# Weight pieces of a decoder layer loaded in pairs, in plain row order

## The chip, the cores and the metric

The kernel runs on the 8 cores of one Trainium2 chip. Each core has its own engines (PE for matmuls, DVE for element-wise work, ACT for activations and copies, POOL, and SP, which here only issues transfers) and 16 DMA engines that bring data from the chip's memory into the core's on-chip memory of 128 partitions. The metric is the device time of the slowest core, in microseconds; lower is better.

## What is computed

One layer of a hybrid decoder for a prompt of 256 positions and 8 sample sequences of 8 positions. All weights are float32. Cut to the matrix products, which are what the kernel streams its weights for:

```python
h = rmsnorm(x, g_mix_pre)
p = h @ w_in                       # 2048 x 4352
ya = pool_mixer(p[..., :o1], ...)  # causal pooling, small maps
yb = short_conv_mixer(...)         # gated convolution over 3 positions
yc = sgu_mixer(...)                # gating within chunks of 128 positions
mix = concatenate([ya, yb, yc]) @ w_out        # 2048 x 2048
x = x + rmsnorm(mix, g_mix_post)
a = rmsnorm(x, g_ffn_pre) @ ffn_up             # 2048 x 11264
gate, val = split(a, 2)
f = (gelu(conv3(gate) + ffn_conv_b) * val) @ ffn_down   # 5632 x 2048
y = x + rmsnorm(f, g_ffn_post)
```

The outputs are y for the prompt and the samples, and the last rows that the next step needs of each mixer.

## The kernel before

The positions are shared out: each core computes 33 prompt positions (plus 2 before them) and one sample sequence. So every core needs every weight, and reads all of them once, each from its own input tensors.

**Pieces.** The four weight matrices are cut by the host into 182 pieces of 1 MB, each 128 partitions x 2048 float32 (8 KB a partition): w_in is pieces 0 to 33, w_out 34 to 49, ffn_up 50 to 137, ffn_down 138 to 181. A piece goes through a chain with one stage per engine:

- SP issues its load (`load`, lines 307 to 312) into slot p % 8 of `raw`, a ring of RAW = 8 slots. From piece 8 on it first waits until `lo_done` says that DVE is done with piece p - 8 (line 310).
- ACT (`split` of the scalar block, line 619) waits for the landing and copies the piece, rounded to the matmul's format, into `w_hi`, a ring of HI = 4 slots.
- DVE (`split` of the vector block, line 856) subtracts: `w_lo` = `raw` - `w_hi`, a ring of LO = 3 slots, and counts `lo_done` up.
- PE (`halves`, lines 358 and 359) multiplies with both halves and counts `piece_used` up, which frees the slots of `w_hi` and `w_lo`.

Between these, ACT and DVE do the norms, gates and convolutions of the layer; PE turns tiles.

**Landing.** Each of the 8 slots has a semaphore `landed`, which the 16 DMA engines raise by 16 in all for each load.

**Order in the source.** The host (`apart`) stores a piece's 128 rows in 4 groups (GROUP = 4): stored row 32 b + a is partition 4 a + b. `interleaved` reads them back in that pattern, so that partition 0 takes stored row 0, partition 1 stored row 32, partition 2 stored row 64, partition 3 stored row 96, partition 4 stored row 1.

**Order of issue.** All loads are issued by SP in the order of the pieces. Pieces 0 to 8, then a few small inputs, pieces 9 to 19, one more small input, and from piece 20 on nothing but pieces. The last five (FINE = 177 and on) come in halves and quarters, with rows of 4 KB and 2 KB, so that the end of the chain is short. Then the output is stored.

Of the kernel before, what the change touches and what calls it, by code (L numbers as in the profile page):

```python
# [28 lines left out]
P = 128  # L29
# [30 lines left out]
PIECE = KQ * C  # L60
# [12 lines left out]
P_OUT = IN_CHUNKS * KQ + 2  # L73
P_UP = P_OUT + ND * KQ
P_DOWN = P_UP + 2 * NU * KQ
PIECES = P_DOWN + ND * NU
# [5 lines left out]
HC = C // 2  # L82
NB = ND + 1
RAW, HI, LO = 8, 4, 3
GROUP = 4


V_PRE, V_FFN, V_NORM = 0, KD, 2 * KD
# [16 lines left out]
def build():  # L105
    nc = bass.Bass("TRN2", target_bir_lowering=False)

    def given(name, shape):
        return nc.dram_tensor(name, shape, F32, kind="ExternalInput").ap()
# [1 line left out]
    def result(name, shape):  # L111
        return nc.dram_tensor(name, shape, F32, kind="ExternalOutput").ap()

    w_in = given("w_in", [P_OUT, P, PIECE])
    w_out = given("w_out", [P_UP - P_OUT, P, PIECE])
    w_up = given("w_up", [P_DOWN - P_UP, P, PIECE])
    w_down = given("w_down", [PIECES - P_DOWN, P, PIECE])
    x_t = given("x_t", [P, KD * NM])
    xx_t = given("xx_t", [P, KD * NX])
    vecs_d = given("vecs", [P, V_ALL])  # L120
# [17 lines left out]
    def weights(p):  # L138
        for src, first in ((w_down, P_DOWN), (w_up, P_UP), (w_out, P_OUT), (w_in, 0)):
            if p >= first:  # L140
                return src[p - first]

    def interleaved(p):

        return weights(p).rearrange("(j g) c -> g j c", j=GROUP)


    at = {}
# [16 lines left out]
    def sb(name, shape, where=None, plus=0, dt=F32):  # L165
        return nc.alloc_sbuf_tensor_at(name, shape, dt, offset=at[where or name] + 32 * -(-plus // 8))

    raw = sb("raw", [P, RAW, PIECE])
# [57 lines left out]
    with ExitStack() as ctx:  # L226
        def sem(name):
            return ctx.enter_context(nc.semaphore(name))
# [4 lines left out]
        landed = [sem(f"landed{i}") for i in range(RAW)]  # L233
        part_landed = [sem(f"part_landed{i}") for i in range(len(PARTS))]
        hi_done, lo_done, piece_used = sem("hi_done"), sem("lo_done"), sem("piece_used")
# [43 lines left out]
        def part_cols(part):  # L279

            a, n = PARTS[part]
            return slice(a * C, (a + n) * C)
# [22 lines left out]
        @block.sync  # L305
        def _(sp):
            def load(p):

                if p >= RAW:
                    sp.wait_ge(lo_done, p - RAW + 1)  # L310
                sp.dma_start(raw[:, p % RAW, :],
                             interleaved(p)).then_inc(landed[p % RAW], 16)

            sp.dma_start(xt[:, :, :].rearrange("p k t -> p (k t)"), x_t).then_inc(xt_in, 16)
            sp.dma_start(vecs[:, :], vecs_d).then_inc(vecs_in, 16)
            for p in range(2):
                load(p)
            sp.dma_start(xxt[:, :, :].rearrange("p k t -> p (k t)"), xx_t).then_inc(xxt_in, 16)
            load(2)
            sp.dma_start(consts[0:NX, 0:K_Z], consts_d[0:NX, 0:K_Z]).then_inc(consts_in, 16)  # L320
            sp.dma_start(consts[0:SR, K_Z:K_ALL], consts_d[0:SR, K_Z:K_ALL]).then_inc(consts_in, 16)
            for p in range(3, 9):
                load(p)

            sp.wait_ge(x_summed, 1)
            sp.dma_start(p_sb[NM:NM + PH, X0:X0 + POOL_W], pool_hist).then_inc(pool_hist_in, 16)
            sp.dma_start(ws[0:LOW, 0, :, :].rearrange("p h q -> p (h q)"), ws_d[0:LOW, :]).then_inc(ws_in, 16)
            sp.dma_start(ws[0:NX, 1, :, :].rearrange("p h q -> p (h q)"), ws_d[LOW:LOW + NX, :]).then_inc(ws_in, 16)
            sp.dma_start(bias_row[:, :], bias_d).then_inc(bias_in, 16)
            sp.dma_start(norm_rows[32:MR, :], sgu_norm.to_broadcast([MR - 32, SGU_W])).then_inc(norm_in, 16)  # L330
            for p in range(9, 20):
                load(p)

            sp.wait_ge(early_lo, 2)
            sp.dma_start(z_sb[NM:NM + CH, :], conv_hist).then_inc(conv_hist_in, 16)
            for p in range(20, FINE):
                load(p)
            for p in range(FINE, PIECES):
                sp.wait_ge(lo_done, p - RAW + 1)
                for part in PARTS_OF[p - FINE]:  # L340
                    o = part_cols(part)
                    sp.dma_start(raw[:, p % RAW, o],
                                 interleaved(p)[:, :, o]).then_inc(part_landed[part], 16)
            for n in range(ND):
                sp.wait_ge(y_done, n + 1)
                sp.dma_start(y_out[:, n * C:(n + 1) * C], f_sum[:, n * C:(n + 1) * C]).then_inc(y_stored, 16)
            sp.wait_ge(y_stored, 16 * ND)
            sp.wait_ge(stored, 16 * 3)
            sp.wait_ge(xa_stored, 16 * 3)
# [261 lines left out]
        def _(act):  # L611
            def split(first, last):

                for p in range(first, last + 1):
                    act.wait_ge(landed[p % RAW], 16 * (p // RAW + 1))

                    if p >= HI:
                        act.wait_ge(piece_used, p - HI + 1)
                    act.activation(w_hi[:, p % HI, :], raw[:, p % RAW, :], ACT.Copy).then_inc(hi_done, 1)  # L619
# [18 lines left out]
            act.wait_ge(gained, 1)  # L638
            act.activation(a1[:, :, 0:NM], xg[:, :, :], ACT.Copy).then_inc(early_hi, 1)
            split(0, 1)  # L640
            root(M_X, 1, SM, 1)
            act.wait_ge(xxt_in, 16)
            act.activation(sq_x[:, :, :], xxt[:, :, :], ACT.Square).then_inc(x_squared, 1)
            split(2, 2)
            act.wait_ge(gained, 2)
            act.activation(ax_hi[:, :, :], xxt[:, :, :], ACT.Copy).then_inc(early_hi, 1)
# [26 lines left out]
            for n in range(ND):  # L673
                split(n + 3, n + 3)
                x_rows(n)
# [711 lines left out]
```

## Time and profile before

| What | Value |
|---|---|
| Time, median of 2 runs | 600.21 us (599.05 to 601.37) |
| The profiled execution, its own time | 599.62 us |
| Its span, slowest core (core 5) | 598.0 us |
| Spans of the 8 cores | 595.2 to 598.0 us |
| DVE busy | 487.9 us (82%) |
| PE busy | 457.0 us (76%) |
| ACT busy | 404.6 us (68%) |
| Read from memory by a core | 192.85 MB |

The table's busy times are those of the slowest core. An engine's busy time is a union over its instructions; DMA engines are told apart from it and shown as the mean busy share of the core's 16. The span runs from the first to the last instruction; the time contains a little more around it.

### The profile page before, as it was taken

How to read it: one execution, taken by the hardware profiler on the slowest of the kernel's cores; microseconds unless marked ns; L12 is line 12 of the kernel's file. 1: busy time of each engine (PE TensorE's matmuls, PEld its weight loads, DVE VectorE, ACT ScalarE, POOL GpSimd, SP SyncE). 2: the span in 40 equal slices, each digit the busy share in tenths (PEclk: the TensorE clock that was granted, in tenths of full speed). 3: DMA queues.
4: the chain of work that ended last, by engine and by line, in shares of the span. 5: the costliest groups of instructions: out<-in, count | busy, mean ns of one | idle time of the engine just before them, and what ended most of it. 6: DMA issues, size and time to landing. Idle time of an engine off the chain costs nothing.

```text
span 598.0 us, 6739 instructions; the slowest of 8 cores (595.2 to 598.0 us)
## 1 busy us (share of the span) xinstructions
PE 457.0 (76%) x2012; PEld 326.7 (55%) x2012; DVE 487.9 (82%) x465; ACT 404.6 (68%) x320; POOL 10.9 (2%) x28
## 2 busy tenths in 40 slices
PE   4799989887774977977768787697876877676774
PEld 4577757664443655654545455465654544344573
DVE  2776797998789999898888888889887877787886
ACT  4765785766786778666667676666766676576763
POOL 2020000100000000000000000000000000000000
PEclk9899987899996989899899898988989999989998
DMA  8999999999999999999999999999999999999991
GB/s 229 323 340 326 337 334 341 335 309 345 325 342 334 338 333 339 336 335 333 339 334 338 330 340 333 345 336 337 334 343 338 336 338 338 317 345 340 330 293 49
DMA packets 28999, 193.87 MB, mean 324 GB/s; under 512 B 3576, under 2 KB 3849, under 8 KB 6308
## 3 DMA queue, kind: packets, MB, share of 16 engines
q1 hardware_dynamic: 28660, 193.24, 96.6%
q8 instruction: 17, 0.28, 0.2%
q0 software_dynamic: 304, 0.21, 0.1%
q14 instruction: 18, 0.15, 0.1%
HBM read 192.85 MB, written 0.58 MB: 323 GB/s over the span
## 4 chain that ended last, share of the span: by engine, by line
DMA 50%; PE 18%; DVE 14%; ACT 9%; issue 7%; SPq 1%; DVEq 0%; ACTq 0%
DMA raw<-w_up 24%; DMA raw<-w_down 17%; DVE w_lo L856 11%; ACT w_hi L619 8%; DMA raw<-w_out 7%; PE acc L358 6%; PE acc L359 6%; DMA raw<-w_in 3%; DVE gate_y L1110 1%; PE acc L395 1%; PE acc L393 1%; PE acc L394 1%; DVE gate_y L1108 1%; PE tp L358 1%; PE tp L450 0%
## 5 line engine op out<-in xcount | busy, mean ns | idle before, releaser
L856 DVE TENSOR_TENSOR w_lo<-raw,w_hi 128x2048 fp32r<-128x2048 f32 x177 | 402.1, 2289 | 87.7 <-ACT w_hi L619 64.1
L619 ACT ACTIVATE w_hi<-raw 128x2048 fp32r<-128x2048 f32 x177 | 336.7, 1912 | 139.1 <-DMA raw<-w_up 56.4
L358 PE MATMUL acc<-w_hi,mix 128*112 128x512 f32 x416 | 178.4, 429 | 68.4 <-DVE w_lo L856 67.4
L359 PE MATMUL acc<-w_lo,mix 128*112 128x512 f32 x416 | 172.3, 414 | 0.0
L358 PEld LDWEIGHTS acc<-w_hi,mix 128*112 128x112 f32 x416 | 77.3, 186 | 116.9 <-issue 95.7
L358 PE MATMUL acc<-w_hi,h_st 128*112 128x512 f32 (+1 forms) x176 | 66.1, 385 | 35.1 <-DVE w_lo L856 34.4
L359 PEld LDWEIGHTS acc<-w_lo,mix 128*112 128x112 f32 x416 | 77.8, 187 | 21.0
L358 PE MATMUL acc<-w_hi,a 128*122 128x512 f32 (+1 forms) x144 | 60.5, 424 | 9.6 <-DVE w_lo L856 9.2
L359 PE MATMUL acc<-w_lo,h_st 128*112 128x512 f32 (+1 forms) x176 | 63.5, 370 | 0.0
L358 PEld LDWEIGHTS acc<-w_hi,h_st 128*112 128x112 f32 x176 | 31.1, 177 | 56.0 <-issue 49.9
L359 PE MATMUL acc<-w_lo,a 128*122 128x512 f32 (+1 forms) x144 | 59.1, 414 | 0.0
L358 PEld LDWEIGHTS acc<-w_hi,a 128*122 128x122 f32 x144 | 29.1, 202 | 19.5 <-issue 13.3
L359 PEld LDWEIGHTS acc<-w_lo,h_st 128*112 128x112 f32 x176 | 31.3, 178 | 5.8
L359 PEld LDWEIGHTS acc<-w_lo,a 128*122 128x122 f32 x144 | 29.1, 202 | 5.6
L1110 DVE SCALAR_TENSOR_TENSOR gate_y<-tp,vecs_sb,gate_y 128x43 f32<-128x43 f32 x88 | 17.0, 256 | 2.3
L773 ACT ACTIVATE gate_sb<-acc,small 112x512 f32<-112x512 f32 x11 | 7.6, 687 | 15.4 <-PE acc L359 13.3
L365 PE MATMUL tp<-ones,sq_m 128*122 128x1 f32 x32 | 6.7, 345 | 8.8 <-ACT sq_m L637 8.8
L865 DVE TENSOR_TENSOR w_lo<-raw,w_hi 128x512 fp32r<-128x512 f32 (+1 forms) x14 | 12.0, 915 | 1.5 <-ACT w_hi L632 1.5
L632 ACT ACTIVATE w_hi<-raw 128x512 fp32r<-128x512 f32 (+1 forms) x14 | 10.7, 808 | 3.4 <-DMA raw<-w_down 3.4
L358 PE MATMUL tp<-w_hi,h_st 128*112 128x256 f32 x44 | 11.5, 295 | 2.0 <-DVE w_lo L865 2.0
L548 PEld LDWEIGHTS tp<-consts_sb,val_sb 112*128 112x128 f32 x88 | 11.5, 191 | 1.1
L539 PEld LDWEIGHTS tp<-consts_sb,gate_sb 112*128 112x128 f32 x88 | 11.5, 191 | 1.1
(146 smaller groups left out, 282.7 us busy)
## 6 DMA issues: line engine op xcount, KB each, us to landing
raw<-w_up SPq DMA_DIRECT2D x88, 1024.0 KB, 19.9
raw<-w_down SPq DMA_DIRECT2D x39, 1024.0 KB, 20.4
raw<-w_in SPq DMA_DIRECT2D x34, 1024.0 KB, 17.0
raw<-w_out SPq DMA_DIRECT2D x16, 1024.0 KB, 19.3
raw<-w_down SPq DMA_DIRECT2D x6, 512.0 KB, 19.0
raw<-w_down SPq DMA_DIRECT2D x8, 256.0 KB, 15.6
xxt<-xx_t SPq DMA_DIRECT2D x1, 640.0 KB, 14.1
xt<-x_t SPq DMA_DIRECT2D x1, 464.0 KB, 4.4
```

The source lines that it names most:

```text
L358: pe.matmul(bank, lhs, hi, start=first, stop=False)
L359: return pe.matmul(bank, lhs, lo, start=False, stop=last)
L365: ins = pe.matmul(tp[0][0:SM, 0:1], sq_m[:, k, :], ones[:, 0:1], start=k == 0, stop=k == KD - 1)
L393: pe.matmul(bank, ax_hi[:, k, :], hi, start=first, stop=False)
L539: ins = pe.matmul(tp[c % 2][:, j * NZ:(j + 1) * NZ], gate_sb[0:SR, c % 2, j * P:(j + 1) * P], consts[0:SR, K_Z:K_Z + NZ], start=True, stop ...
L548: ins = pe.matmul(tp[2 + c % 2][:, j * NR:(j + 1) * NR], val_sb[0:SR, c % 2, j * P:(j + 1) * P], consts[0:SR, K_SUM:K_SUM + NR], start=Tru ...
L619: act.activation(w_hi[:, p % HI, :], raw[:, p % RAW, :], ACT.Copy).then_inc(hi_done, 1)
L632: act.activation(w_hi[:, p % HI, o], raw[:, p % RAW, o], ACT.Copy).then_inc(hi_done, 1)
L773: act.activation(gate_sb[0:SR, c % 2, :], acc[up_bank(c, 0)][0:SR, :], ACT.Copy, scale=small[0:SR, S_R2:S_R2 + 1]).then_inc(gate_out, 1)
L856: dve.tensor_tensor(w_lo[:, p % LO, :], raw[:, p % RAW, :], w_hi[:, p % HI, :].bitcast(F32), ALU.subtract).then_inc(lo_done, 1)
L865: dve.tensor_tensor(w_lo[:, p % LO, o], raw[:, p % RAW, o], w_hi[:, p % HI, o].bitcast(F32), ALU.subtract).then_inc(lo_done, 1)
L1110: ins = dve.scalar_tensor_tensor(out=y, in0=zi, scalar=wi, in1=y, op0=ALU.mult, op1=ALU.add)
```

## The change

Pieces 20 to 175 (PAIRED to UNPAIRED - 1) are loaded two per transfer. A pair (p, p + 1), p even, fills two neighbouring slots of `raw`, and its transfer is 128 rows of 16 KB: partition by partition, 8 KB of piece p and 8 KB of piece p + 1. The host stores a pair's rows in the order of the partitions (PAIR_GROUP = 1). SP waits for `lo_done` of the second slot's last piece, issues once, and raises the semaphore of the first slot; ACT waits on that one for both pieces. Pieces 0 to 19 and 176 to 181 keep their transfers and the 4 row groups. The weight tensors get another shape, two pieces to a row; nothing else changes, neither the arithmetic nor the slots.

```diff
--- before.py
+++ after.py
@@ -82,7 +82,8 @@
 HC = C // 2
 NB = ND + 1
 RAW, HI, LO = 8, 4, 3
-GROUP = 4
+GROUP, PAIR_GROUP = 4, 1
+PAIRED, UNPAIRED = 20, (PIECES - 5) // 2 * 2
 
 
 V_PRE, V_FFN, V_NORM = 0, KD, 2 * KD
@@ -111,10 +112,10 @@
     def result(name, shape):
         return nc.dram_tensor(name, shape, F32, kind="ExternalOutput").ap()
 
-    w_in = given("w_in", [P_OUT, P, PIECE])
-    w_out = given("w_out", [P_UP - P_OUT, P, PIECE])
-    w_up = given("w_up", [P_DOWN - P_UP, P, PIECE])
-    w_down = given("w_down", [PIECES - P_DOWN, P, PIECE])
+    w_in = given("w_in", [P_OUT // 2, 2 * P * PIECE])
+    w_out = given("w_out", [(P_UP - P_OUT) // 2, 2 * P * PIECE])
+    w_up = given("w_up", [(P_DOWN - P_UP) // 2, 2 * P * PIECE])
+    w_down = given("w_down", [(PIECES - P_DOWN) // 2, 2 * P * PIECE])
     x_t = given("x_t", [P, KD * NM])
     xx_t = given("xx_t", [P, KD * NX])
     vecs_d = given("vecs", [P, V_ALL])
@@ -138,11 +139,18 @@
     def weights(p):
         for src, first in ((w_down, P_DOWN), (w_up, P_UP), (w_out, P_OUT), (w_in, 0)):
             if p >= first:
-                return src[p - first]
+                return src[(p - first) // 2]
 
     def interleaved(p):
 
-        return weights(p).rearrange("(j g) c -> g j c", j=GROUP)
+        return weights(p).rearrange("(h j g c) -> h g j c", h=2, j=GROUP, c=PIECE)[p % 2]
+
+    def interleaved_pair(p):
+
+        return weights(p).rearrange("(j g c) -> g j c", j=PAIR_GROUP, c=2 * PIECE)
+
+    def paired(p):
+        return PAIRED <= p < UNPAIRED
 
 
     at = {}
@@ -306,6 +314,12 @@
         def _(sp):
             def load(p):
 
+                if paired(p):
+                    if p % 2 == 0:
+                        sp.wait_ge(lo_done, p + 1 - RAW + 1)
+                        sp.dma_start(raw[:, p % RAW:p % RAW + 2, :].rearrange("p s c -> p (s c)"),
+                                     interleaved_pair(p)).then_inc(landed[p % RAW], 16)
+                    return
                 if p >= RAW:
                     sp.wait_ge(lo_done, p - RAW + 1)
                 sp.dma_start(raw[:, p % RAW, :],
@@ -612,7 +626,8 @@
             def split(first, last):
 
                 for p in range(first, last + 1):
-                    act.wait_ge(landed[p % RAW], 16 * (p // RAW + 1))
+                    first_of = p - p % 2 if paired(p) else p
+                    act.wait_ge(landed[first_of % RAW], 16 * (first_of // RAW + 1))
 
                     if p >= HI:
                         act.wait_ge(piece_used, p - HI + 1)
@@ -1321,11 +1336,20 @@
     narrow = ffn_down[0][:, wide:].reshape(NF, P, 2, HC).transpose(2, 0, 1, 3).reshape(NU, 2 * KQ, P, HC)
     wdown_p = np.concatenate([pieces(ffn_down[0][:, :wide], KQ, C).reshape(-1, P, PIECE),
                               narrow.transpose(0, 2, 1, 3).reshape(NU, P, PIECE)])
-    def apart(w):
-
-        return np.ascontiguousarray(w.reshape(-1, P // GROUP, GROUP, PIECE).transpose(0, 2, 1, 3).reshape(-1, P, PIECE))
-
-    shared = {"w_in": apart(win_p), "w_out": apart(wout_p), "w_up": apart(wup_p), "w_down": apart(wdown_p),
+    def apart(w, first):
+
+        out = np.empty((len(w) // 2, 2 * P * PIECE), np.float32)
+        for i in range(len(out)):
+            if PAIRED <= first + 2 * i < UNPAIRED:
+                rows = w[2 * i:2 * i + 2].transpose(1, 0, 2).reshape(P // PAIR_GROUP, PAIR_GROUP, 2 * PIECE)
+                out[i] = rows.transpose(1, 0, 2).reshape(-1)
+            else:
+                rows = w[2 * i:2 * i + 2].reshape(2, P // GROUP, GROUP, PIECE)
+                out[i] = rows.transpose(0, 2, 1, 3).reshape(-1)
+        return out
+
+    shared = {"w_in": apart(win_p, 0), "w_out": apart(wout_p, P_OUT), "w_up": apart(wup_p, P_UP),
+              "w_down": apart(wdown_p, P_DOWN),
               "g_mix_post": np.ascontiguousarray(g_mix_post), "g_ffn_post": np.ascontiguousarray(g_ffn_post),
               "sgu_norm": np.ascontiguousarray(sgu_norm)}
```

## Rows read from the trace of the kernel before

**Rows 1.** The page: first line, 40 slices, DMA queues.
```profile
span 598.0 us, 6739 instructions; the slowest of 8 cores (595.2 to 598.0 us)
...
DMA  8999999999999999999999999999999999999991
GB/s 229 323 340 326 337 334 341 335 309 345 325 342 334 338 333 339 336 335 333 339 334 338 330 340 333 345 336 337 334 343 338 336 338 338 317 345 340 330 293 49
DMA packets 28999, 193.87 MB, mean 324 GB/s; under 512 B 3576, under 2 KB 3849, under 8 KB 6308
...
q1 hardware_dynamic: 28660, 193.24, 96.6%
```

**Rows 2.** Windows of core 5, steady part (columns in its second line).
```profile
core 5 of [0, 1, 2, 3, 4, 5, 6, 7], span 598.0 us
core 5: us, PE busy (x) PEld busy (x) DVE busy (x) ACT busy (x) POOL busy (x), PEclk, DMA share, GB/s
191.00:196.00 5.00, 5.00 (x19) 3.72 (x18) 4.39 (x7) 4.73 (x11) 0.00 (x0) 0.78 0.98 330
196.00:201.00 5.00, 4.76 (x22) 3.21 (x21) 4.90 (x6) 3.77 (x4) 0.00 (x0) 1.00 1.01 344
200.00:300.00 100.00, 79.27 (x339) 56.55 (x338) 89.15 (x99) 70.62 (x51) 0.00 (x0) 0.95 1.00 336
240.00:560.00 320.00, 240.77 (x986) 165.34 (x985) 265.31 (x253) 215.60 (x151) 0.58 (x1) 0.95 1.00 337
300.00:400.00 100.00, 75.56 (x318) 53.87 (x316) 84.42 (x96) 67.50 (x48) 0.00 (x0) 0.93 1.00 337
400.00:500.00 100.00, 76.71 (x313) 51.20 (x312) 84.00 (x84) 69.32 (x53) 0.58 (x1) 0.97 1.00 337
```

**Rows 3.** Chain of waits, 304 to 333 us: start us, us, what.
```profile
304.21 1.92 ACT w_hi L619
...
306.29 2.30 DVE w_lo L856
...
308.66 19.98 DMA raw<-w_up
...
328.78 1.92 ACT w_hi L619
...
330.86 2.30 DVE w_lo L856
...
333.23 20.57 DMA raw<-w_up
```

**Rows 4.** Line 311, the loads: issues, who waited, issue to landing.
```profile
L311 SPq DMA_DIRECT2D raw<-w_up x88: 534/535/536, 153.9 to 426.8; - x88
...
  ACT w_hi L619: 118.0, 111
...
DMA to landing us min/median/max: 9.1/20.0/28.4
```

**Rows 5.** Waits of the SP queue: total us, times, longest us.
```profile
SPq L310 <- DVE w_lo L856: 436.1, 169, 9.4
```

**Rows 6.** Windows of core 5, short stretches (columns as above).
```profile
7.20:12.50 5.30, 3.70 (x18) 3.73 (x19) 2.35 (x2) 3.71 (x4) 1.91 (x4) 1.00 1.01 301
12.90:16.50 3.60, 3.47 (x15) 3.31 (x16) 2.45 (x2) 0.81 (x2) 0.00 (x0) 1.00 1.01 317
375.00:380.00 5.00, 4.22 (x22) 3.08 (x22) 4.31 (x3) 3.04 (x3) 0.00 (x0) 1.00 1.02 362
530.00:531.00 1.00, 1.00 (x4) 0.75 (x3) 1.00 (x1) 0.78 (x3) 0.00 (x0) 0.50 1.08 426
563.50:573.00 9.50, 6.85 (x55) 6.28 (x54) 8.03 (x5) 7.02 (x6) 0.00 (x0) 1.00 0.98 304
```

**Rows 7.** Windows of core 7: tail and steady part.
```profile
563.50:573.00 9.50, 6.00 (x47) 5.40 (x46) 6.82 (x4) 6.15 (x5) 0.00 (x0) 1.00 0.99 281
240.00:560.00 320.00, 244.04 (x1000) 168.78 (x1000) 267.14 (x255) 216.35 (x153) 0.58 (x1) 0.94 1.00 337
```

**Rows 8.** Timeline of DVE, 180 to 193 us: start, us, instruction.
```profile
180.73 2.28 DVE L856 TENSOR_TENSOR w_lo<-raw,w_hi 128x2048 fp32r<-128x2048 f32 x1
...
190.69 2.28 DVE L856 TENSOR_TENSOR w_lo<-raw,w_hi 128x2048 fp32r<-128x2048 f32 x1
```

**Rows 9.** Timeline of DVE in the tail (idle time before in brackets).
```profile
569.28 2.29 DVE L856 TENSOR_TENSOR w_lo<-raw,w_hi 128x2048 fp32r<-128x2048 f32 x1 [0.71 <-ACT w_hi L619]
572.33 2.29 DVE L856 TENSOR_TENSOR w_lo<-raw,w_hi 128x2048 fp32r<-128x2048 f32 x1 [0.76 <-ACT w_hi L619]
...
579.99 1.23 DVE L865 TENSOR_TENSOR w_lo<-raw,w_hi 128x1024 fp32r<-128x1024 f32 x1 [0.50 <-ACT w_hi L632]
582.20 1.23 DVE L865 TENSOR_TENSOR w_lo<-raw,w_hi 128x1024 fp32r<-128x1024 f32 x1 [0.98 <-ACT w_hi L632]
```

## The prediction

> **What bounds the kernel now.** I read the page's slices first, then the windows, then the chain of waits, and last the waits of the SP queue. In the slices and the queue line [rows 1] the reader is to see that the 16 DMA engines are busy nearly all of the time: q1, which carries the weights, holds 96.6% of 16 engines' span, and only the first slice and the last are below nine tenths. No compute engine comes near that. The windows make it exact [rows 2]: over 240 to 560 us, a stretch of nothing but whole pieces, the DMA share is 1.00 at 337 GB/s, while DVE, the busiest engine, works 265.31 of 320 us (83%), ACT 215.60 and PE 240.77. So no pause between transfers is left to take away there, and the pace is the rate at which busy DMA engines move rows: a piece of 1.0486 MB takes 1.0486/337 = 3.11 us.
>
> The chain [rows 3] seems to tell something else: DMA 20 us, ACT 1.92, DVE 2.30, and again DMA 20 us. Read it as a ring of eight slots. A slot is issued, its transfer stands 20 us behind the six before it (6 x 3.11 = 18.7), is split in 1.92 + 2.30 us, and is issued again; 8 pieces x 3.11 = 24.9 us is the length of that loop. The 20 us are queueing, not latency: the shortest transfer from issue to landing took 9.1 us, and the median is 20.0 [rows 4]. ACT waits for a landing 111 times, 118.0 us in all [rows 4]. Hence the SP queue's 436.1 us of waits on DVE [rows 5] cost nothing as long as transfers stand in line, and compute waits for the weights. A change to compute would be worth nothing here; a change of the rate would be worth nearly all of itself.
>
> **The change, part by part.** Pieces 20 to 175 are 156 of the 182: 156 x 1.0486 = 163.6 MB, at 337 GB/s 485.4 us. Everything else (start, pieces 176 to 181, the end) stays as it is.
>
> *Fewer issues and completions.* 78 DMA issues of 535 ns [rows 4] leave the SP queue, 42 us. They lie under SP's waits for DVE [rows 5], so they are worth 0, from either side, because SP waits for a slot, not for its own time. For completions the same holds as far as they occupy DMA engines, which goes into the rate.
>
> *Rows of 16 KB in place of 8 KB.* This is the term that decides, and no row of before has a 16 KB row of weights. With 8 KB rows, 16 engines at 337 GB/s take 16 x 8192 B / 337 = 389 ns for a row. For a price per row I look at other lengths. In the tail, 563.5 to 573 us, what arrives is mostly halves of pieces, in rows of 4 KB: 304 GB/s on core 5 [rows 6], 281 on core 7 [rows 7], so 216 to 233 ns per row. By core 5 a row costs 2 x 216 - 389 = 42 ns beside its bytes; a 16 KB row would take 2 x 389 - 42 = 735 ns, which is 356 GB/s. That is the upper end of the gain: 163.6/356 = 459.5 us, 25.9 us less. The other end is nothing: at the start, rows of 5 KB ran at 317 GB/s (12.9 to 16.5 us) right behind rows of 8 KB at 301 (7.2 to 12.5) [rows 6], where a price per row would have made the short rows the slower ones. The engines can also do more than 337 with the rows they have: 426 GB/s over 530 to 531 us at a share of 1.08 (394 for a share of 1.00), and 362 at 1.02 (355) over 375 to 380 [rows 6]. So a good part of the 389 ns is time in which an engine waits for something outside it, and whether that comes per row or per byte the trace doesn't say. Since one stretch shows the price and the other denies it, I take the middle, 346 GB/s: 163.6/346 = 472.8 us, **12.6 us less**.
>
> *Plain order.* Before, the partitions 4a to 4a+3 of a piece come from stored rows 32 apart (256 KB), and the partitions 4, 8, 12, ... from neighbouring rows. After, 2 MB are read as they lie, so that partitions four apart lie 64 KB apart. No row of before shows whole pieces in another order. Bounds from the nearest rows: no loss (337 stays), and 301 GB/s, the slowest whole pieces ran, when all transfers had just begun together [rows 6]; that would be 163.6/301 = 543.5 us, 58 us more. I take 0: in the steady stretch windows hundreds of us apart give the same 336 or 337, on core 5 as on core 7 [rows 2, 7], which looks like an average over collisions rather than one lucky order. 301 is the far end, 337 the nearer row, because the pair stretch is steady too.
>
> *Two slots at a time.* A pair is issued only when DVE has split the second piece of the pair that held its slots (line 310's count goes up by one), and both pieces land together. From a landing that takes 2.08 us to DVE's start and twice 2.30 [rows 3], 6.7 us. In a loop of 24.9 us, 18.2 remain from issue to landing, and without the pair's own 6.2 there are 12.0 us of work ahead of it in line; now it is 20.0 - 3.1 = 16.9. These 12 us are the cover. Where compute is latest, DVE's splits end at 183.0 and at 193.0 us [rows 8], and SP waits 9.4 us, its longest, 6.8 more than its mean of 436.1/169 = 2.6 [rows 5]. Of the cover 5.2 us remain there, or 2.9 if a second piece has to be split after the delay. Now nothing is lost at that place: the windows of 191 to 201 us have shares of 0.98 and 1.01 [rows 2]. But a transfer is as late as its slowest engine, and the fast engines run dry earlier. Bounds: 0, and one pair's time, 6 us, for engines that stop and start again. I take **+2 us**. If that cover were gone in every turn of the ring, each pair would add up to 2.3 us, 78 x 2.3 = 180 us; the share of 1.00 over 320 us and a DVE with 17% to spare speak against it [rows 2].
>
> *The seam at the end.* Piece 174 now lands with 175, some 3.1 us later than alone, and DVE has two splits to do at once. DVE idles 0.71, 0.76, 0.50 and 0.98 us there before its next steps [rows 9], 2.95 us that absorb most of this. Bounds 0 and 3.1; I take **+1 us**. At the other seam (piece 20 waits for its mate) transfers are in line, so 0.
>
> *Sum.* -12.6 + 2 + 1 = -9.6 us. The profiled execution took 599.62 us (span 598.0), 0.6 below the median of 600.21: 599.6 - 9.6 = **590.0 us**.
>
> **The rivals.** *The full price of a row is saved* (for: the 4 KB tail; against: the 5 KB start). At 356 GB/s: 599.6 - 25.9 + 3 = 577 us.
>
> *Nothing is gained* because the memory sets 337 GB/s however it is asked. For it: all eight cores end within 595.2 to 598.0 us [rows 1], cores 5 and 7 move the same 337 over 240 to 560 us [rows 2, 7], while an engine's own pace is higher (394). Against it: 4 KB rows get less. Time: 599.6 + 3 = 603 us. The Trainium skill (HBM Reference, Specifications) puts a core's share at about 358 GB/s when both cores of a pair stream; by that estimate 163.6/358 = 457 us would be the floor of the stretch, and the trace, at 337, neither reaches it nor shows what holds it off. A row cut into 8 KB packets again, so that the change isn't what it says, would end in this case too.
>
> *The plain order collides*, the rival on the slower side. Place: the memory side of pieces 20 to 175. Engines that start together with equal strides would ask the same part of the memory at once, as at the start, where whole pieces ran at 301. Halfway, at 319 GB/s: 163.6/319 = 512.9, so 27.5 + 3 more, 630 us. It decides (2%, 12 us) from 163.6/(485.4 + 12 - 3), below 331 GB/s. The Trainium skill (DMA: Bandwidth & Descriptors, The descriptor swizzle) gives each engine the partitions in fours; by that the engines would read neighbouring 8 KB rows before and rows 64 KB apart after, which no view of before shows.
>
> *The ring runs dry* after all: 180 us at worst as worked out above; a tenth of it is 18 us, 610 to 620 us.
>
> **How the numbers follow.** Forecast, 341 to 351 GB/s, 583 to 597 us: 0.36. Full price, over 351, below 583: 0.17. Nothing, 331 to 341, 597 to 612: 0.27. Collision: 0.17; dry ring: 0.03. About 2% is what a measurement of this kernel can tell from no change: 588.2 to 612.2 us. Faster is the full price and the forecast from 347 GB/s on, 0.17 + 0.4 x 0.36 = 0.31; slower the last two, 0.20; within 2% the rest, 0.49. The range reaches from the full price (576) into the collision (616), with 0.05 left out below and 0.15 above; the forecast's own is 583 to 597.
>
> **What would show it.** The windows over 240 to 560 us: DMA share 1.00 and 346 GB/s (right), 356, 337 or below 331 for the rivals. Packets [rows 1]: 9,984 fewer rows and 1,248 fewer completions, some 17,800 in place of 28,999, if a 16 KB row stays whole. A dry ring shows as a share clearly below 1.00, a collision as a low rate at a share of 1.00. Issue to landing should stay about 20 us and more for a pair, and DVE's idle time before w_lo should fall with the rate. Wrong is the prediction if the rate is below 337 at full share (order) or the share falls (slots).

## The result, and the profile after

The changed kernel takes 605.0 us (median of 11 runs, 602.69 to 607.68) beside 600.62 us before: ratio 1.0073, 95% interval 1.0054 to 1.0092. It is slower, by 4.4 us, where 9.6 us less were forecast; 0.7% is inside the 2% that the prediction counted as no change, but clear of the scatter of the runs. The profiled execution took 605.68 us, with a span of 604.1 us on its slowest core.

The page after: first line, slices, queues [rows 1].

```profile
span 604.1 us, 6583 instructions; the slowest of 8 cores (595.4 to 604.1 us)
...
DMA  8999999999999899999999999999999999999981
GB/s 237 325 331 329 335 340 330 337 329 335 333 332 341 278 310 327 336 324 344 338 332 341 334 342 338 343 338 345 337 337 343 337 343 331 332 336 332 322 250 31
DMA packets 17766, 193.86 MB, mean 321 GB/s; under 512 B 2328, under 2 KB 2601, under 8 KB 5060
...
q1 hardware_dynamic: 17428, 193.24, 96.3%
```

The rows stayed whole, as worked out: 17,766 packets. The DMA digits are as high as before but for one 8, at 196 to 211 us, and q1 holds 96.3% of a longer span. In the GB/s line most slices are as before or a little better, but two, at 278 and 310, stand out. They lie at 196 to 227 us. The windows of the slowest core, core 4, and of core 5, which was shown before [rows 2], narrow it down (columns: PE, PEld, DVE, ACT, POOL busy, granted clock, DMA share, GB/s). Core 4 after:

```profile
180.00:220.00 40.00, 27.51 (x114) 19.84 (x114) 37.50 (x58) 31.35 (x37) 0.49 (x1) 0.83 0.94 304
195.00:205.00 10.00, 10.00 (x35) 7.16 (x35) 9.27 (x12) 8.61 (x13) 0.00 (x0) 0.78 0.82 280
198.00:199.00 1.00, 1.00 (x3) 0.68 (x3) 0.67 (x2) 1.00 (x3) 0.00 (x0) 0.50 0.72 262
199.00:200.00 1.00, 1.00 (x5) 0.70 (x4) 1.00 (x1) 1.00 (x2) 0.00 (x0) 0.75 0.40 172
200.00:201.00 1.00, 1.00 (x6) 0.79 (x5) 0.92 (x3) 0.67 (x3) 0.00 (x0) 1.00 0.23 82
205.00:215.00 10.00, 9.16 (x44) 6.71 (x43) 9.38 (x6) 7.93 (x6) 0.00 (x0) 1.00 0.99 288
240.00:560.00 320.00, 245.63 (x969) 170.40 (x969) 261.83 (x263) 210.42 (x152) 0.58 (x1) 0.91 1.00 337
```

Core 5 after:

```profile
196.00:201.00 5.00, 4.95 (x21) 3.46 (x19) 4.28 (x10) 4.82 (x9) 0.00 (x0) 0.93 0.76 280
240.00:560.00 320.00, 243.48 (x972) 168.22 (x971) 262.74 (x261) 211.03 (x153) 0.58 (x1) 0.93 1.00 338
```

For comparison core 4 of the kernel before, in the stretch that wasn't shown:

```profile
180.00:220.00 40.00, 27.84 (x114) 19.84 (x115) 37.51 (x56) 31.00 (x36) 0.49 (x1) 0.84 0.99 336
195.00:205.00 10.00, 9.45 (x40) 6.24 (x39) 9.28 (x9) 7.82 (x7) 0.00 (x0) 1.00 1.00 334
205.00:215.00 10.00, 8.04 (x39) 5.74 (x37) 9.61 (x18) 8.82 (x6) 0.00 (x0) 1.00 1.00 343
```

Two readings. Over 240 to 560 us, where 346 GB/s were forecast, the rate is 337 and 338 at a share of 1.00: long rows in plain order brought next to nothing. Over 180 to 220 us the share falls to 0.94 on core 4 and the rate from 336 to 304 GB/s; within it, 195 to 205 us has a share of 0.82. That stretch, called the dip from here on, loses 40 x (336 - 304)/336 = 3.8 us; the other cores have it too (291 to 318 GB/s on the eight, shares of 0.90 to 0.96). It has two parts. DMA engines without work are 40 x (1 - 0.94) = 2.4 us of it; the rest is a slow restart: over 205 to 215 us they are busy again (0.99), but at 288 GB/s where the kernel before had 343. What slows the restart was not traced.

The chain [rows 3] in the steady part, the loads' line [rows 4] and the SP queue's waits [rows 5], all after, on core 4:

```profile
321.75 1.92 ACT w_hi L634
...
323.84 1.92 DVE w_lo L871
326.05 2.30 DVE w_lo L871
...
328.40 18.62 DMA raw<-w_up
```

```profile
L320 SPq DMA_DIRECT2D raw<-w_up x44: 327/328/328, 160.2 to 435.1; - x44
...
DMA to landing us min/median/max: 10.8/18.1/20.4
```

```profile
SPq L319 <- DVE w_lo L871: 465.5, 78, 13.5
```

A pair's loop is a split of two pieces (1.92 us of ACT and two splits of DVE, of the first of which the chain counts 1.92) and 18 to 19 us of standing in line; the median from issue to landing is 18.1 us, where 18.2 were worked out (the prediction's list of signs said some 20 and more for a pair; that sign missed). SP's mean wait is 465.5/78 = 6.0 us, its longest 13.5. Around the dip and in the tail, DVE's timeline after, on core 4 (rows 8 and 9 are core 5's):

```profile
184.68 2.28 DVE L871 TENSOR_TENSOR w_lo<-raw,w_hi 128x2048 fp32r<-128x2048 f32 x1
...
194.63 2.28 DVE L871 TENSOR_TENSOR w_lo<-raw,w_hi 128x2048 fp32r<-128x2048 f32 x1
```

```profile
563.70 4.50 DVE L871 TENSOR_TENSOR w_lo<-raw,w_hi 128x2048 fp32r<-128x2048 f32 x2 [2.16 <-ACT w_hi L634]
569.89 2.29 DVE L871 TENSOR_TENSOR w_lo<-raw,w_hi 128x2048 fp32r<-128x2048 f32 x1 [1.69 <-ACT w_hi L634]
...
575.62 6.70 DVE L871 TENSOR_TENSOR w_lo<-raw,w_hi 128x2048 fp32r<-128x2048 f32 x3
582.23 4.62 DVE L880 TENSOR_TENSOR w_lo<-raw,w_hi 128x1024 fp32r<-128x1024 f32 x4
...
587.11 2.35 DVE L880 TENSOR_TENSOR w_lo<-raw,w_hi 128x1024 fp32r<-128x1024 f32 x2
```

Here DVE's split that ended at 186.96 was followed by one that ended at 196.91: 9.95 us apart, as before (183.0 and 193.0), so compute's delay itself has not grown. In the tail DVE idles 2.16 and 1.69 us before the first pieces of two pairs, and from 575.62 on it works through the loads that are left without a gap, where it idled four times before.

### The profile page after: what moved, and what is told of

The parts are those of the page before. It is cut to its first block, busy times and chain, and to the rows that moved or that the text cites. A ratio compares the mean times of both kernels' runs of the same rounds, so it can differ in the third digit from the quotient of the medians.

```text
span 604.1 us, 6583 instructions; the slowest of 8 cores (595.4 to 604.1 us)
## 1 busy us (share of the span) xinstructions
PE 467.6 (77%) x2012; PEld 336.5 (56%) x2012; DVE 484.8 (80%) x465; ACT 399.6 (66%) x320; POOL 11.0 (2%) x28
## 2 busy tenths in 40 slices
DMA packets 17766, 193.86 MB, mean 321 GB/s; under 512 B 2328, under 2 KB 2601, under 8 KB 5060
## 3 DMA queue, kind: packets, MB, share of 16 engines
q1 hardware_dynamic: 17428, 193.24, 96.3%
## 4 chain that ended last, share of the span: by engine, by line
DMA 45%; DVE 19%; PE 18%; issue 9%; ACT 7%; SPq 1%; DVEq 1%; ACTq 0%
DMA raw<-w_up 21%; DMA raw<-w_down 15%; DVE w_lo L871 14%; ACT w_hi L634 6%; PE acc L372 6%; DMA raw<-w_out 6%; PE acc L373 6%; DMA raw<-w_in 3%; DVE gate_y L1125 1%; PE acc L409 1%; PE acc L407 1%; PE acc L408 1%; DVE gate_y L1123 1%; PE tp L372 0%; DVE f_sum L1031 0%
## 5 line engine op out<-in xcount | busy, mean ns | idle before, releaser
L634 ACT ACTIVATE w_hi<-raw 128x2048 fp32r<-128x2048 f32 x177 | 332.2, 1907 | 149.8 <-DMA raw<-w_up 60.4
L372 PE MATMUL acc<-w_hi,mix 128*112 128x512 f32 x416 | 183.8, 442 | 67.0 <-DVE w_lo L871 64.5
L373 PE MATMUL acc<-w_lo,mix 128*112 128x512 f32 x416 | 177.4, 427 | 0.0
L372 PEld LDWEIGHTS acc<-w_hi,mix 128*112 128x112 f32 x416 | 80.7, 194 | 114.5 <-issue 90.9
L373 PEld LDWEIGHTS acc<-w_lo,mix 128*112 128x112 f32 x416 | 81.0, 195 | 23.1
L372 PE MATMUL acc<-w_hi,h_st 128*112 128x512 f32 (+1 forms) x176 | 68.6, 399 | 29.8 <-DVE w_lo L871 28.6
L373 PE MATMUL acc<-w_lo,h_st 128*112 128x512 f32 (+1 forms) x176 | 66.2, 386 | 0.0
L372 PEld LDWEIGHTS acc<-w_hi,h_st 128*112 128x112 f32 x176 | 32.7, 186 | 49.7 <-issue 42.7
L1123 DVE TENSOR_SCALAR gate_y<-tp,vecs_sb 128x43 f32<-128x43 f32 x44 | 11.0, 315 | 0.0
## 6 DMA issues: line engine op xcount, KB each, us to landing
raw<-w_up SPq DMA_DIRECT2D x44, 2048.0 KB, 18.1
raw<-w_out SPq DMA_DIRECT2D x8, 2048.0 KB, 18.1
```

What stands on the lines that cost most here:

```text
L372: pe.matmul(bank, lhs, hi, start=first, stop=False)
L373: return pe.matmul(bank, lhs, lo, start=False, stop=last)
L1123: ins = dve.tensor_scalar(y, zi, wi, vec(V_FBIAS + KQ * c + j, 1), ALU.mult, ALU.add)
```

## The experiments

Twelve kernels were run, in three sets, each beside the kernel before on the same chip. They take the change apart into its three parts: long rows, order, two slots at a time. The expectations weigh two theories. Theory A: the memory gives about 337 GB/s however it is asked, and the whole loss is the dip, where the ring runs dry. Theory B: long rows do raise the rate, and plain order gives the gain back. For each run, the rows of two windows on its slowest core are shown: 180 to 220 us and 240 to 560 us, columns as above.

### The coarse ring alone

*e4*: the kernel before with its own 1 MB transfers, issued under the pair's wait, and ACT waiting for both landings.

```diff
+                if PAIRED <= p < UNPAIRED:
+                    if p % 2 == 0:
+                        sp.wait_ge(lo_done, p + 1 - RAW + 1)
-                if p >= RAW:
+                elif p >= RAW:
...
                     act.wait_ge(landed[p % RAW], 16 * (p // RAW + 1))
+                    if PAIRED <= p < UNPAIRED and p % 2 == 0:
+                        act.wait_ge(landed[(p + 1) % RAW], 16 * ((p + 1) // RAW + 1))
```

> The kernel before with its own transfers (1 MB, 8 KB rows, 4 groups), but pieces 20 to 175 issued two at a time under the pair's wait, and ACT waiting for both landings. Only the coarser ring is left of the change. Theory A: the dip of 180 to 220 us is there (share 0.90 to 0.96, some 4 us lost), time 603 to 606 us. If the loss comes from the transfers themselves (2 MB, 16 KB rows, order): 599 to 601 us.

Measured: 604.05 us, ratio 1.0060 (1.0039 to 1.0081). The windows, on core 4:

```profile
180.00:220.00 40.00, 27.48 (x116) 19.45 (x115) 37.51 (x57) 30.83 (x37) 0.49 (x1) 0.87 0.92 296
240.00:560.00 320.00, 242.56 (x965) 167.54 (x966) 260.53 (x255) 209.48 (x152) 0.58 (x1) 0.93 1.00 336
```

The dip is there, with nothing else of the change in the kernel, as theory A had it; the restart is slow here too, 271 to 295 GB/s on the eight cores over 205 to 215 us. *e12* keeps that rule for pieces 44 to 71 alone:

```diff
-PAIRED, UNPAIRED = 20, 176
+PAIRED, UNPAIRED = 44, 72
```

> The kernel before, its own transfers, with the pair's wait and joint landing for pieces 44 to 71 alone. If the coarse ring loses only where compute is latest: the dip is there (share 0.90 to 0.97), time 602 to 605 us, as with the rule on all 156 pieces (604.05). If it loses along the whole way as well: 599.5 to 601.5 us.

Measured: 603.86 us, ratio 1.0072 (1.0051 to 1.0093). On core 6:

```profile
180.00:220.00 40.00, 26.62 (x114) 18.60 (x113) 37.21 (x57) 30.17 (x37) 0.49 (x1) 0.87 0.92 295
240.00:560.00 320.00, 240.11 (x978) 165.74 (x979) 266.42 (x257) 216.22 (x153) 0.58 (x1) 0.95 1.00 337
```

28 pieces cost as much as all 156. So the coarse ring loses at one place, where compute is latest, and along the rest of the way, the seam at piece 174 included, nothing that these runs can tell apart. *e3* is the other half of this: the changed kernel with single slots until piece 71.

```diff
-PAIRED, UNPAIRED = 20, (PIECES - 5) // 2 * 2
+PAIRED, UNPAIRED = 72, (PIECES - 5) // 2 * 2
```

> The changed kernel with pairs only from piece 72 on, so that the stretch at 180 to 220 us has its eight single slots back. Theory A: the dip goes (share 0.99, about 337 GB/s over 180 to 220 us), time 598 to 602 us. If the loss is spread over all pairs or sits in the tail, two thirds of it stay: 603 to 604 us.

Measured: 601.72 us, ratio 1.0041 (1.0019 to 1.0063). On core 0:

```profile
180.00:220.00 40.00, 28.85 (x114) 21.16 (x115) 37.51 (x56) 30.66 (x35) 0.49 (x1) 0.79 1.00 336
240.00:560.00 320.00, 249.08 (x972) 172.96 (x971) 258.18 (x251) 206.42 (x149) 0.58 (x1) 0.90 1.00 335
```

The dip is gone, and so is a part of the loss. Of the rest, 0.0041 x 600 = 2.5 us, little is in the loading of a core: the mean of the eight cores' spans rose by 0.6 us only (table below), and the other 2 us are the slowest core ending further behind the mean.

### The order alone, and the long rows alone

*e2*: the kernel before, single transfers, with pieces 20 to 175 in plain order (the host stores those rows plainly).

```diff
-        return weights(p).rearrange("(j g) c -> g j c", j=GROUP)
+        return weights(p).rearrange("(j g) c -> g j c", j=1 if PLAIN <= p < UNPLAIN else GROUP)
```

> The kernel before, single transfers of 8 KB rows, with pieces 20 to 175 in plain order. Theory A: rate unchanged (336 to 338 GB/s), share 0.99 and more over 180 to 220 us, time 598 to 602 us. Theory B (plain order costs what long rows gain): the rate falls to 330 GB/s or less, time 608 us or more.

Measured: 603.60 us, ratio 1.0062 (1.0049 to 1.0075). On core 6:

```profile
180.00:220.00 40.00, 28.59 (x119) 20.53 (x120) 37.51 (x55) 30.62 (x35) 0.49 (x1) 0.83 1.00 339
240.00:560.00 320.00, 239.85 (x972) 165.12 (x970) 261.04 (x252) 212.79 (x150) 0.58 (x1) 0.94 1.00 335
```

Neither theory had the size: plain order costs 0.6%, less than B asked for, more than A allowed. *e1* does the reverse, pairs with 4 groups, and *e9* lies between, with 2:

```diff
-GROUP, PAIR_GROUP = 4, 1
+GROUP, PAIR_GROUP = 4, 4      # e1
+GROUP, PAIR_GROUP = 4, 2      # e9
+GROUP, PAIR_GROUP = 4, 8      # e10
```

> Pairs as in the changed kernel, 16 KB rows, but stored and read in 4 row groups like the single pieces. Theory A (the memory side sets about 337 GB/s whatever the rows' length and order; the loss is a ring of slots that runs dry at 180 to 220 us): 336 to 340 GB/s over 240 to 560 us, a DMA share of 0.90 to 0.96 over 180 to 220 us, time 602 to 608 us, ratio 1.005 to 1.01. Theory B (longer rows gain and plain order gives it back): the rate rises to 344 GB/s or more, time 590 to 596 us.

> The changed kernel with 2 row groups for the pairs in place of 1 (plain order gave 605.0 us, 4 groups 599.8). If the order costs by how far apart the neighbouring partitions' rows lie in memory (partitions four apart: 64 KB with 1 group, 32 KB with 2, 16 KB with 4), the time lies between: 601 to 604 us, with 338.5 to 340 GB/s over 240 to 560 us. If only the 4-group order is special: 604 to 606 us.

Measured: e1 599.76 us, ratio 0.9997 (0.9983 to 1.0011); e9 601.62 us, ratio 1.0031 (1.0015 to 1.0047). The rows of e1 (core 0), then of e9 (core 5):

```profile
180.00:220.00 40.00, 25.98 (x110) 18.28 (x109) 37.51 (x56) 32.12 (x38) 0.49 (x1) 0.86 0.90 306
240.00:560.00 320.00, 250.15 (x980) 173.39 (x981) 264.21 (x254) 210.96 (x152) 0.58 (x1) 0.91 1.00 339
```

```profile
180.00:220.00 40.00, 26.67 (x113) 19.01 (x112) 37.50 (x56) 31.43 (x37) 0.49 (x1) 0.83 0.98 314
240.00:560.00 320.00, 245.72 (x978) 170.16 (x979) 263.58 (x254) 211.19 (x152) 0.58 (x1) 0.93 1.00 338
```

With 4, 2 and 1 groups, that is with partitions four apart lying 16, 32 and 64 KB apart, the ratios are 0.9997, 1.0031 and 1.0073: the order costs more the further apart they lie. e1 and e4 both have the coarse ring and 4 groups; e1 has 16 KB rows in one transfer where e4 has 8 KB rows in two. So 0.9997 - 1.0060 = -0.0063 is what long rows bring together with the larger transfer and the fewer issues. Of e1, theory A had the dip and the rate right, but its time (602 to 608 us) was too long, and B's (590 to 596) too short: both parts are at work. e9 came within its 601 to 604 us. *e10* went on, to 8 groups, expecting still nearer rows. It does not have them: in 8 groups partitions 4 apart lie 64 rows of 16 KB, 1 MB, apart, and only those 8 apart are neighbours.

> The same with 8 row groups. If nearer rows go on gaining: 597 to 599 us and 341 GB/s or more over 240 to 560 us. If 4 groups are enough: 599 to 601 us. The dip at 180 to 220 us stays (share 0.90 to 0.96).

Measured: 853.45 us; no ratio is given, its executions scatter from 840.9 to 856.0. One window of core 2, 200 to 400 us:

```profile
200.00:400.00 200.00, 124.60 (x414) 87.71 (x414) 116.34 (x137) 95.25 (x87) 0.49 (x1) 0.78 1.01 220
```

The rate is 220 GB/s with the DMA engines busy all of the time (1.01) and as many packets as in the changed kernel (17,766): each row takes longer, none is waited for. Nothing expected this, and it wasn't followed up. Besides the 1 MB distance, 8 groups leave 16 runs of rows in the transfer's outer dimension where the others have 32 or more, so that more than the order in memory may differ. It is no fourth point of the series.

### The price of a row

*e6*: the kernel before, plain order, each partition's 8 KB stored and read as two rows of 4 KB. It is e2 with rows half as long, and with that in another order: partitions four apart lie 16 KB apart in place of 32, the halves of a partition 512 KB.

```diff
+                if SHORT <= p < UNSHORT:
+                    sp.dma_start(raw[:, p % RAW, :].rearrange("p (h c) -> p h c", h=2),
+                                 weights(p).rearrange("r c -> (r c)").rearrange(
+                                     "(h p c) -> p h c", h=2, c=PIECE // 2)
+                                 ).then_inc(landed[p % RAW], 16)
+                    return
```

> The kernel before with pieces 20 to 175 in plain order and each partition's 8 KB read as two rows of 4 KB, 128 KB x 4 = 512 KB apart; single transfers of 1 MB. Beside the same with 8 KB rows (335.5 GB/s over 240 to 560 us, 603.6 us) it gives the price of a row. The prediction's price of 42 ns: 304 GB/s, about 650 us. A price of 6 to 8 ns, as between 8 and 16 KB: 330 GB/s, 609 to 614 us. No price: 602 to 605 us.

Measured: 613.85 us, ratio 1.0237 (1.0221 to 1.0253). On core 6:

```profile
180.00:220.00 40.00, 27.52 (x114) 19.81 (x114) 37.50 (x58) 31.96 (x38) 0.49 (x1) 0.83 1.00 325
240.00:560.00 320.00, 237.86 (x960) 163.55 (x958) 261.13 (x262) 209.95 (x149) 0.58 (x1) 0.94 1.00 328
```

Against e2 that is 1.0237 - 1.0062 = 0.0175, 10.5 us of 600, for 156 x 128/16 = 1248 rows more on each DMA engine: 8.4 ns a row, what the other order does included. From 8 to 16 KB, 0.0063 x 600 = 3.8 us for 624 rows less: 6.1 ns a row, the larger transfers included. The prediction had read 42.

### What holds the rate

*e7* and *e8* launch the kernel before on fewer cores; the outputs of the others are copies.

```diff
-    r = run_bass_kernel_spmd(_PROGRAM[0], maps, core_ids=list(range(NCORES))).results
+    r = run_bass_kernel_spmd(_PROGRAM[0], maps[:1], core_ids=list(range(1))).results   # e8: 2
```

> The kernel before on core 0 alone (the other seven do nothing, their outputs are copies of core 0's). If what holds 337 GB/s is a memory that the cores share: over 390 GB/s where compute lets it, a DMA share under 1.00, and a time set by DVE and ACT, 510 to 545 us. If the core's own DMA engines, or its on-chip memory beside busy compute engines, set it: 337 GB/s, 595 to 600 us.

> The kernel before on cores 0 and 1 alone (the other outputs are copies). If a pair of cores shares a memory: about 337 GB/s each as with all eight, 593 to 600 us. If the eight share one limit: like one core alone, 510 to 545 us.

Measured: one core 546.74 us, two cores 601.32 us (one run each). Windows of the one core, then its chain of work that ended last by engine (share of the span), and its loads' line:

```profile
100.00:170.00 70.00, 61.18 (x256) 41.43 (x254) 65.20 (x45) 54.35 (x43) 2.72 (x5) 0.95 0.99 386
240.00:560.00 320.00, 251.86 (x1122) 179.71 (x1120) 281.83 (x284) 222.92 (x176) 0.58 (x1) 0.94 0.87 340
```

```profile
PE 40%; DVE 26%; issue 23%; ACT 9%; DVEq 1%; DMA 1%; ACTq 0%
  ACT w_hi L619: 1.3, 2
...
DMA to landing us min/median/max: 4.7/7.4/20.7
```

Windows of core 0 with core 1 beside it:

```profile
180.00:220.00 40.00, 28.46 (x113) 20.79 (x114) 37.51 (x56) 30.84 (x35) 0.49 (x1) 0.78 1.00 336
240.00:560.00 320.00, 241.77 (x984) 166.90 (x984) 266.24 (x254) 214.22 (x151) 0.58 (x1) 0.94 1.00 336
```

Alone, a core moved 386 GB/s over 100 to 170 us at a share of 0.99; later its engines idle (0.87), transfers land in 7.4 us, and ACT waited for the landing of a whole piece twice in the run. DMA is 1% of the chain that ended last: compute sets the 546.7 us. Both times came out 1 to 2 us above what was expected (510 to 545, 593 to 600), and 386 GB/s just under the 390. With one neighbour the rate is 336, as with seven. So what holds it is shared by cores 0 and 1, and 337 GB/s is a core's half of it; that the shared thing is the memory no run here shows. The Trainium skill (HBM Reference, Specifications) says that the two cores of a pair share a memory, about 358 GB/s each. The runs agree on the sharing, but over 240 to 560 us no core reached the figure with both at work (342 at most, in e11); single windows of 5 us did, 362 over 375 to 380 us before [rows 6].

### Parts put together

*e5*: 16 KB rows in 4 groups, but pieces 44 to 71 single; *e11* keeps only 48 to 63 single.

```diff
-GROUP, PAIR_GROUP = 4, 1
-PAIRED, UNPAIRED = 20, (PIECES - 5) // 2 * 2
+GROUP, PAIR_GROUP = 4, 4
+SPANS = ((20, 44), (72, 176))      # e11: ((20, 48), (64, 176))
+def paired(p):
+    return any(a <= p < b for a, b in SPANS)
...
+    def arrivals(p):
+        return 16 * sum(not (paired(q) and q % 2) for q in range(p % RAW, p + 1, RAW))
```

> Pairs with 16 KB rows in 4 row groups for pieces 20 to 43 and 72 to 175; pieces 44 to 71, which are in the ring at 180 to 220 us, stay single. If the three parts found add up (long rows gain about 1% of the rate, plain order gives half of it back, the coarse ring loses 4 us at 180 to 220 us): 340 GB/s over 240 to 560 us, share 0.99 and more over 180 to 220 us, time 594 to 597 us, ratio 0.990 to 0.995. If the gain of the long rows needs the pairs everywhere, or the ring loses elsewhere too: 598 to 600 us.

> 16 KB rows in 4 groups for all of pieces 20 to 175 but 48 to 63, where the version before it kept 44 to 71 single (597.6 us). If 16 single pieces are cover enough where compute is latest: share 0.99 over 180 to 220 us, time 596 to 598 us. If the dip needs more of them: share 0.95 to 0.98, 598 to 600 us.

Measured: e5 597.63 us, ratio 0.9974 (0.9958 to 0.9990); e11 598.33 us, ratio 0.9970 (0.9956 to 0.9984). The rows of e5, then of e11, core 1 in both:

```profile
180.00:220.00 40.00, 28.88 (x117) 20.57 (x118) 37.52 (x54) 30.00 (x34) 0.49 (x1) 0.83 1.00 341
240.00:560.00 320.00, 246.89 (x982) 170.36 (x981) 262.19 (x253) 209.49 (x151) 0.58 (x1) 0.93 1.00 338
```

```profile
180.00:220.00 40.00, 26.60 (x112) 19.06 (x112) 37.50 (x56) 31.70 (x36) 0.49 (x1) 0.86 0.99 333
240.00:560.00 320.00, 247.01 (x983) 170.44 (x984) 264.21 (x254) 211.10 (x153) 0.58 (x1) 0.93 1.00 338
```

Both are faster than the kernel before, by 0.3%, and the dip is gone or nearly so. Both times lie at the edge between their expectations, and the gain is smaller than the parts promised (0.5 to 1%). Over 240 to 560 us the pieces are loaded alike in e1, e5 and e11, but the eight cores moved 339 to 341, 337 to 338 and 338 to 342 GB/s; so what long rows bring is not one fixed price, and why stays open. A part of the missing gain is that pairs let the cores end further apart. Over all executions, the mean of the eight cores' spans and the slowest core's were:

| Kernel | mean core, us | slowest core, us |
|---|---|---|
| before (23 runs) | 596.9 | 598.4 |
| e5 | 594.1 | 596.5 |
| e1 | 595.8 | 598.2 |
| e3 | 597.5 | 601.0 |
| e4 | 599.4 | 602.2 |
| the changed kernel | 599.8 | 603.2 |

The metric is the slowest core. Its distance from the mean is about 1.5 us before and 2.0 (e11) to 3.5 (e3) with pairs or with the pair's rule, while e2 and e6, which have neither, show 1.8 and 1.4. Why the cores drift apart stays open.

## Why the prediction was wrong, step by step

The three parts in ratios, on a way from the kernel before to the changed one: ring +0.0060 (before to e4), long rows in larger transfers -0.0063 (e4 to e1), plain order +0.0076 (e1 to the changed kernel). In microseconds of 600: +3.6 - 3.8 + 4.6 = +4.4, each uncertain by about 1.5. That they give the measured difference proves nothing, as each step starts where the last one ended; what speaks for them is that the dip's windows give 3.8 us for the ring, and e2 gives 3.7 for the order by another way. Forecast were +2 (and +1 at the seam), -12.6, and 0.

- *What bounds the kernel* was read rightly: DMA engines always busy, the rate decides, waits of SP cost nothing while transfers stand in line. What holds the rate was left open there; e7 and e8 show a limit that a core shares with its neighbour.
- *Rows of 16 KB* is the step that failed most, by size: 3.8 us were saved, not 12.6, the larger transfers and fewer issues included. The price of 42 ns a row came from the tail, where 4 KB rows ran at 281 to 304 GB/s. In the steady part they run at 328 (e6), so most of the tail's loss isn't a price of its rows; what else slows it wasn't tried. The start had denied the price, and the middle of the two was no better founded than either: the two stretches differ from the steady part in more than row length.
- *Plain order* is the step that failed by sign: "I take 0" was +4.6 us (e1, e9) or +3.7 in single transfers (e2). The argument, that equal windows looked like an average over collisions, was no argument: a constant order gives constant windows too. That order could cost was named among the rivals, but priced from the start's 301 GB/s, at 30 us; it was far weaker. That rows collide in the memory, as that rival had it, is not shown; shown are lower rates at a share of 1.00 (335 GB/s in e2). The order had been chosen in the kernel before, and the trace of one order can't tell what another costs. The Trainium skill (DMA: Bandwidth & Descriptors, The descriptor swizzle) has each engine take partitions in fours; the growth of the cost with the distance between partitions four apart agrees with that, but which engine read which row was not traced.
- *Two slots at a time* was right in mechanism, place and sign, and short in size: 3.6 us (e4), 4.3 (e12) for 2 taken. The cover was reckoned as 12.0 us less 6.8 less 2.3, so 2.9 left. SP's longest wait became 13.5 us, 7.5 over its mean, less than the 12 of cover, and still the share fell to 0.82: on core 4 it went 0.72, 0.40, 0.23 from one microsecond to the next, so the engines ran dry one after the other and not together. The reckoning with one line for all 16 leaves that out, though the prediction named it in words, and the slow restart too.
- *The seam at the end* (+1) wasn't measured by itself. e4 has the pair's rule there and e12 hasn't, and e4 isn't the slower (ratios 1.0060 and 1.0072), so no cost shows; 1 us is less than these runs can tell.
- *Fewer issues*, worth 0, wasn't tried by itself; it is inside the step from e4 to e1.
- *Cores that end further apart* had no term in the sum. By the table the mean core rose by 2.9 us, 596.9 to 599.8, and the slowest by 4.8: nearly 2 us of the loss are this. They lie inside the three parts above, not beside them.
- Of the rivals, "nothing is gained" came nearest (597 to 612 us, 0.27), but its reason, a memory that gives the same rate however it is asked, fell: 328 GB/s with 4 KB rows, 335 with 8 KB rows in plain order, 339 with 16 KB rows in 4 groups, 220 with 8 groups. That its time was near is luck: it is what a gain and two losses came to.

## What to carry to other kernels

Where DMA engines are busy all of the time and several transfers stand in line, expect little from larger transfers and longer rows (6 to 8 ns a row here); look first at what the rate is shared with. Before giving up slots for size, find the place where the consumer is latest, and count what is then left in line for the DMA engine that runs dry first, not for the mean; add what the restart costs. A stretch at the start or end is a poor price list for the middle: cost a size or an order by a stretch in the same state, or keep it unknown on both sides.

## What the runs showed that was not expected

The order of rows in memory matters by itself: 0.6% for 8 KB rows (e2), 0.8% for 16 KB rows (e1 to the changed kernel), and in 8 row groups the rate is 220 GB/s with the engines busy throughout, beside 339 in 4 groups (e10, e1). A line that runs dry costs twice, once while engines idle and once more while they restart, at 288 GB/s in place of 343 on core 4. A core alone is held by its compute at 546.7 us, 9% under the time with its neighbour (e7, e8): by this one run, that is about all that faster loading could give with all cores at work.
